# A decoder block on eight cores: x loaded in pairs of chunks, squares summed by VectorE, evictions issued right behind their products

### Which function is being tuned?

```python
D_MODEL, SEQ, MEM_LEN, H_MEM, MEM_HD = 1024, 512, 256, 4, 128
Q_LORA, KV_LORA, D_FF, EPS = 384, 256, 2816, 1e-6
# mixer, on xn = rmsnorm(x):
h = xn @ w_in                      # c_q 384, c_kv 256, k_rope 32, q_f, k_f, v_f 512 each, f_logit 8
q = rmsnorm(c_q) @ w_uq            # 8 heads, 64 + 32 (rope)
k_nope, v = rmsnorm(c_kv) @ w_ukv  # 8 heads, 64 + 64
o_mla = causal_attention(q, (k_nope, rope(k_rope)), v)
o_fox = causal_attention(q_f, k_f, v_f, bias = cumsum(log_sigmoid(f_logit + f_bias)))
h = x + concat(rmsnorm(o_mla), rmsnorm(o_fox)) @ w_out
# memory cross-attention
q = rmsnorm(h) @ w_mq ; k, v = rmsnorm(mem) @ w_mkv
h = h + softmax(q k' * MEM_HD**-0.5) v @ w_mo
# feed-forward
xn = rmsnorm(h)
h = h + (silu(xn @ w_gate) * (xn @ w_up)) @ w_down
out = rmsnorm(h)
```

### Which lines change?

- x is loaded in four transfers of two chunks, and the ckvf weights in four slabs of two pieces.
- VectorE adds the squares of x and of the memory, and scales the core's own columns in one instruction (before: GpSimd, eight). Squares of chunks 0 to 4 are made in the loop over x, the last three between kf0's products.
- In STEPS the evictions ("take") of uk, uv, mq, wom0 and mo0 stand right behind their products, "S", MLA, 0 stands behind mixT and ssq, and cq behind krT and ckv row.
- Products of zeros (3, 2 and 2) stand around MPV and moT; the opening ones are 16 for 14.
- resid is multiplied by the final gain as each half of down arrives; the last instruction multiplies by one value per row. The two halves of the output are stored from two queues.
- zeros_bf and mask_bf get memory of their own (they shared one place), which the later zeros products need.

```diff
@@ -45,7 +45,7 @@
-GEMMS = {"ckvf": (CKVF, KD, 1), "cq": (Q_LORA, KD, 2), "kf0": (256, KD, 4), "kf1": (256, KD, 4), "qf": (512, KD, 2),
+GEMMS = {"ckvf": (CKVF, KD, 2), "cq": (Q_LORA, KD, 2), "kf0": (256, KD, 4), "kf1": (256, KD, 4), "qf": (512, KD, 2),
...
@@ -87,27 +87,27 @@
-STEPS = [("warm",)]
+STEPS = [("constant", 0, 16)]
-    STEPS += [("x", _k)] + gemm("ckvf", _k, _k + 1)
-STEPS += [("x", KD)] + gemm("kf0", 0, 1) + take("ckvf") + gemm("kf0", 1, 2) + [("x stats",)] + gemm("kf0", 2, 3)
-STEPS += [("ckvT", 0), ("ckvT", 1)] + gemm("kf0", 3, 5) + [("x row",), ("forget",)] + gemm("kf0", 5, 6) + [("krT",)]
-STEPS += gemm("kf0", 6, 7) + [("ckv row",)] + gemm("kf0", 7) + gemm("kf1", 0, 1) + take("kf0") + [("forget log",)]
-STEPS += gemm("cq", 0, 4) + gemm("kf1", 1, 2) + gemm("cq", 4) + take("cq") + [("masks",)] + gemm("kf1", 2, 3)
-STEPS += [("forget halves",)] + gemm("kf1", 3, 4) + [("cqT",), ("cq sum",)] + gemm("qf", 0, 4) + gemm("kf1", 4, 5)
-STEPS += gemm("qf", 4) + take("qf") + gemm("kf1", 5, 6) + [("cum",)] + gemm("uq") + gemm("kf1", 6, 7) + [("qfT",)] + take("uq")
-STEPS += gemm("kf1", 7) + gemm("vf", 0, 1) + take("kf1") + [("qnT",), ("qrT",)] + gemm("vf", 1, 2) + [("S", FOX, 0)]
+    STEPS += [("x", _k)] + gemm("ckvf", _k, _k + 1) + ([("sq", _k - 3)] if _k >= 3 else [])
+STEPS += gemm("kf0", 0, 1) + take("ckvf") + gemm("kf0", 1, 2) + [("sq", 5)] + gemm("kf0", 2, 3) + [("ckvT", 0), ("ckvT", 1), ("sq", 6)]
+STEPS += gemm("kf0", 3, 4) + [("sq", 7)] + gemm("kf0", 4, 5) + [("x stats",)] + gemm("kf0", 5) + gemm("kf1", 0, 1) + [("x row",), ("own",)]
+STEPS += take("kf0") + [("forget",)] + gemm("kf1", 1, 2) + [("krT",), ("ckv row",)] + gemm("cq") + take("cq") + [("forget log",)]
+STEPS += gemm("kf1", 2, 3) + [("masks",)] + gemm("kf1", 3, 4) + [("forget halves",), ("cqT",), ("cq sum",)] + gemm("qf", 0, 4)
+STEPS += gemm("kf1", 4, 5) + gemm("qf", 4) + take("qf") + gemm("kf1", 5, 6) + [("cum",)] + gemm("uq") + take("uq") + gemm("kf1", 6, 7)
+STEPS += [("qfT",)] + gemm("kf1", 7) + take("kf1") + [("qnT",), ("qrT",)] + gemm("vf", 0, 2) + [("S", FOX, 0)]
-STEPS += [("mem", 1)] + gemm("vf", 6) + take("vf") + gemm("uk") + attend(FOX, 0) + [("PT", FOX, 2)] + attend(FOX, 1)
-STEPS += [("PT", FOX, 3), ("mem stats",)] + take("uk") + gemm("uv", 0, 1) + attend(FOX, 2) + attend(FOX, 3) + [("PV out", FOX)]
-STEPS += gemm("uv", 1) + [("mem row",), ("S", MLA, 0), ("mixT", FOX), ("ssq", FOX)] + take("uv") + gemm("wof", 0, 3) + [("S", MLA, 1)]
+STEPS += [("mem", 1)] + gemm("vf", 6) + take("vf") + gemm("uk") + take("uk") + attend(FOX, 0) + [("PT", FOX, 2)] + attend(FOX, 1)
+STEPS += [("PT", FOX, 3)] + gemm("uv", 0, 1) + attend(FOX, 2) + attend(FOX, 3) + [("PV out", FOX), ("mem stats",)] + gemm("uv", 1)
+STEPS += take("uv") + [("mixT", FOX), ("ssq", FOX), ("S", MLA, 0), ("mem row",)] + gemm("wof", 0, 3) + [("S", MLA, 1)]
-STEPS += [("PV out", MLA)] + gemm("mk", 3, 4) + [("mixT", MLA), ("ssq", MLA)] + gemm("mk", 4, 5) + gemm("wom0") + gemm("wom1")
-STEPS += take("wom0") + take("wom1") + gemm("mk", 5, 6) + [("hT", 0, 0)] + gemm("mk", 6, 7) + [("hT", 0, 1)] + gemm("mk", 7) + take("mk")
-STEPS += gemm("mq", 0, 4) + [("h sum", 0)] + gemm("mq", 4) + gemm("mv", 0, 1) + take("mq") + gemm("mv", 1, 2) + [("mqT",)]
-STEPS += gemm("mv", 2, 3) + [("MS",)] + gemm("mv", 3, 7) + [("MPT",)] + gemm("mv", 7) + take("mv") + [("MPV",), ("moT",)]
-STEPS += gemm("mo0") + gemm("mo1") + take("mo0") + [("hT", 1, 0)] + take("mo1")
+STEPS += [("PV out", MLA)] + gemm("mk", 3, 4) + [("mixT", MLA), ("ssq", MLA)] + gemm("mk", 4, 5) + gemm("wom0") + gemm("wom1", 0, 2)
+STEPS += take("wom0") + gemm("wom1", 2) + take("wom1") + [("hT", 0, 0)] + gemm("mk", 5, 6) + [("hT", 0, 1)] + gemm("mk", 6) + take("mk")
+STEPS += gemm("mq", 0, 4) + [("h sum", 0)] + gemm("mq", 4) + take("mq") + gemm("mv", 0, 2) + [("mqT",)]
+STEPS += gemm("mv", 2, 3) + [("MS",)] + gemm("mv", 3, 6) + [("MPT",)] + gemm("mv", 6) + take("mv")
+STEPS += [("constant", 1, 3), ("MPV",), ("constant", 2, 2), ("moT",), ("constant", 3, 2)]
+STEPS += gemm("mo0") + take("mo0") + gemm("mo1", 0, 2) + [("hT", 1, 0)] + gemm("mo1", 2) + take("mo1")
...
@@ -227,8 +229,8 @@
-X_RUNS = [(0, 1), (1, 2), (2, 4), (4, 6), (6, 8)]
-X_AHEAD = {("ckvf", 3): 3, ("ckvf", 5): 4}
+X_RUNS = [(0, 2), (2, 4), (4, 6), (6, 8)]
+X_AHEAD = {("ckvf", 2): 2, ("ckvf", 3): 3}
...
@@ -524,6 +525,10 @@
+        def store(queue, s):
+            queue.wait_ge(out_made, 1)
+            queue.dma_start(out[:, s * HALF:(s + 1) * HALF], out_rows[s * OWN:(s + 1) * OWN, :]).then_inc(stored, 16)
@@ -574,9 +579,7 @@
-            sp.wait_ge(out_made, 1)
-            for s in range(SIDES):
-                sp.dma_start(out[:, s * HALF:(s + 1) * HALF], out_rows[s * OWN:(s + 1) * OWN, :]).then_inc(stored, 16)
+            store(sp, 0)
...
@@ -599,31 +602,15 @@
-            def own(k):
-                pool.wait_ge(gains_loaded, 16)
-                pool.wait_ge(x_loaded[x_run(k)], 16)
-                pool.tensor_scalar(x_own[:, k, :], x_raw[:, k, 0:OWN], gain("mix", k), None, ALU.mult).then_inc(own_made, 1)
-                if kind == "x":
-                    k = step[1]
-                    if k < KD:
-                        own(k)
-                    if k > 1:
-                        pool.wait_ge(x_squared, k)
-                        if k > 2:
-                            pool.wait_ge(x_summed, k - 2)
-                        pool.tensor_tensor(acc[:, :], sq[:, 0, :] if k == 2 else acc[:, :], sq[:, (k - 1) % 2, :],
-                                           ALU.add).then_inc(x_summed, 1)
-                    if k == 4:
-                        pool.dma_start(pos_cols[:, :], a["pos_cols"]).then_inc(tables_loaded, 16)
-                        pool.dma_start(rope_tab[:, :, :, :], a["rope"]).then_inc(tables_loaded, 16)
-                        pool.dma_start(f_bias[:, :], a["forget_bias"].partition_broadcast(P)[:, 0, :]).then_inc(tables_loaded, 16)
-                    if k == KD:
-                        pool.dma_start(pos_row[:, :], a["pos_row"].partition_broadcast(P)[:, 0, :]).then_inc(tables_loaded, 16)
-                        pool.dma_start(rope_own[:, :, :], a["rope_own"]).then_inc(tables_loaded, 16)
+                if step == ("x", 0):
+                    pool.wait_ge(x_loaded[2], 16)
+                    pool.dma_start(pos_cols[:, :], a["pos_cols"]).then_inc(tables_loaded, 16)
+                    pool.dma_start(rope_tab[:, :, :, :], a["rope"]).then_inc(tables_loaded, 16)
+                    pool.dma_start(f_bias[:, :], a["forget_bias"].partition_broadcast(P)[:, 0, :]).then_inc(tables_loaded, 16)
+                    pool.dma_start(pos_row[:, :], a["pos_row"].partition_broadcast(P)[:, 0, :]).then_inc(tables_loaded, 16)
+                    pool.dma_start(rope_own[:, :, :], a["rope_own"]).then_inc(tables_loaded, 16)
...
@@ -672,15 +659,6 @@
-                elif kind == "mem":
-                    i = step[1]
-                    pool.wait_ge(mem_squared, i + 1)
-                    s = sq[:, :, :].rearrange("p a n -> p (a n)")
-                    link(pool.tensor_tensor(s[:, 0:HALF], s[:, 0:HALF], s[:, HALF:], ALU.add))
-                    pool.tensor_tensor(mem_acc[:, i, :], s[:, 0:MEM], s[:, MEM:HALF], ALU.add).then_inc(mem_summed, 1)
-                    if i:
-                        pool.wait_ge(mem_summed, i + 1)
-                        pool.tensor_tensor(mem_acc[:, 0, :], mem_acc[:, 0, :], mem_acc[:, 1, :], ALU.add).then_inc(mem_summed, 1)
...
@@ -729,22 +707,22 @@
                 return (0 if fam == FOX else PAIRS) + i
             act.dma_start(gains[:, :], a["gains"]).then_inc(gains_loaded, 16)
-            for i in range(3):
+            for i in range(2):
                 load_x(act, i)
             act.wait_ge(zeros_made, 1)
             act.activation(x_row[:, 0:1], zeros_bf[:, 0:1], ACT.Square)
             act.wait_ge(gains_loaded, 16)
             for at, step in enumerate(STEPS):
                 kind = step[0]
-                if kind == "x" and step[1] < KD:
+                if kind == "x":
                     k = step[1]
                     act.wait_ge(x_loaded[x_run(k)], 16)
                     act.activation(xt[:, k, 0, :], x_raw[:, k, :], ACT.Copy).then_inc(x_hi, 1)
                 for n in SPLITS_AT[at]:
                     split_piece(n)
-                if kind == "x" and step[1] > 0:
-                    k = step[1] - 1
+                if kind == "sq":
+                    k = step[1]
                     if k > 1:
                         act.wait_ge(x_summed, k - 1)
                     act.activation(sq[:, k % 2, :], x_raw[:, k, :], ACT.Square, scale=1.0 / 32).then_inc(x_squared, 1)
@@ -909,6 +887,8 @@
+            store(act, 1)
@@ -953,14 +933,28 @@
             for at, step in enumerate(STEPS):
                 kind = step[0]
-                if kind == "x" and step[1] < KD:
+                if kind == "x":
                     k = step[1]
                     dve.wait_ge(x_hi, k + 1)
```

(53 more changed lines are left out.)

### Where does the old version spend its time?

The page is one execution under the profiler, slowest core; times in us unless marked ns, Lnnn a source line. Parts: engine busy times, 40 slices in busy tenths (PEclk is TensorE's granted clock), DMA queues, the critical chain, the costliest instruction groups (busy, mean ns, idle before and its releaser), DMA issues.

```text
span 244.8 us, 4456 instructions; the slowest of 8 cores (240.7 to 244.8 us)
## 1 busy us (share of the span) xinstructions
PE 220.8 (90%) x1426; PEld 144.7 (59%) x1426; DVE 85.0 (35%) x152; ACT 76.4 (31%) x159; POOL 41.9 (17%) x73
## 2 busy tenths in 40 slices
PE   7568699999999999979599999997799999999990
PEld 2358588776586678767226978775533333456660
DVE  0358877443353665261405347321110100010001
ACT  2456665612443675112405324122103010000000
POOL 2149838612000305010000030100000000000000
PEclk9999999999999999979869999999999999999998
DMA  5999982279999479926657689999999999999601
GB/s 133 263 371 308 291 309 83 88 230 290 332 315 323 127 240 290 329 70 189 233 170 272 180 295 322 336 328 343 349 315 325 308 332 347 346 335 342 218 0 43
DMA packets 19445, 63.16 MB, mean 258 GB/s; under 512 B 2416, under 2 KB 3440, under 8 KB 19424
## 3 DMA queue, kind: packets, MB, share of 16 engines
q1 hardware_dynamic: 18448, 60.86, 75.8%
q0 software_dynamic: 400, 0.96, 1.5%
q10 hardware_dynamic: 576, 1.07, 1.5%
HBM read 62.62 MB, written 0.26 MB: 257 GB/s over the span
## 4 chain that ended last, share of the span: by engine, by line
PE 81%; DMA 5%; issue 4%; POOL 2%; DVE 2%; ACT 2%; SPq 1%; POOLq 0%; ACTq 0%; DVEq 0%
PE bank L1189 34%; PE bank L1181 12%; PE bank L1183 11%; PE bank L1182 11%; DMA w_raw<-in_w 5%; PE bank L1196 4%; PE bank L1419 2%; PE bank L1379 2%; POOL acc L618 1%; PE bank L1203 1%; POOL x_own L605 1%; PE bank L1390 1%; PE bank L1356 1%; PE bank L1386 1%; PE bank L1439 1%
## 5 line engine op out<-in xcount | busy, mean ns | idle before, releaser
L930 DVE SCALAR_TENSOR_TENSOR w_halves<-w_raw,gains,w_halves 128x512 fp32r<-128x512 f32 (+2 forms) x46 | 31.9, 701 | 23.9 <-ACT w_halves L720 23.8
L592 POOL TENSOR_TENSOR stat<-stat,neg_half 128x1 f32<-128x1 f32 (+3 forms) x9 | 7.2, 797 | 144.0 <-DVE stat L1148 94.2
L720 ACT ACTIVATE w_halves<-w_raw,gains 128x512 fp32r<-128x512 f32 (+2 forms) x46 | 27.4, 610 | 13.7 <-PE bank L1183 11.7
L1181 PE MATMUL bank<-w_halves,xt 128*128 128x296 f32 (+1 forms) x64 | 22.9, 358 | 8.1 <-DVE w_halves L930 8.1
L1183 PE MATMUL bank<-w_halves,xt 128*128 128x296 f32 (+1 forms) x64 | 22.0, 344 | 0.0
L1182 PE MATMUL bank<-w_halves,xt 128*128 128x296 f32 (+1 forms) x64 | 22.0, 344 | 0.0
L1181 PEld LDWEIGHTS bank<-w_halves,xt 128*128 128x128 f32 x64 | 12.0, 188 | 12.9 <-issue 11.7
L1189 PE MATMUL bank<-w_raw,h_t 128*64 128x512 f32 (+2 forms) x84 | 17.1, 526 | 0.0
L959 DVE TENSOR_TENSOR xt<-x_raw,xt 128x512 fp32r<-128x512 f32 x8 | 9.1, 1141 | 15.0 <-ACT xt L742 15.0
L1181 PE MATMUL bank<-xt,w_halves 128*128 128x512 f32 x32 | 13.6, 426 | 0.0
L1037 DVE SCALAR_TENSOR_TENSOR hidden<-bank,stat,silu 128x512 f32<-128x512 f32 (+1 forms) x3 | 2.1, 706 | 32.8 <-PE bank L1189 32.8
(11 more groups left out here) (251 smaller groups left out, 403.0 us busy)
## 6 DMA issues: line engine op xcount, KB each, us to landing
w_raw<-in_w SPq DMA_DIRECT2D x47, 512.0 KB, 7.8
late_x<-in_w SPq DMA_DIRECT2D x22, 512.0 KB, 8.5
w_raw<-in_w SPq DMA_DIRECT2D x13, 384.0 KB, 10.2
late_halves<-in_w SPq DMA_DIRECT2D x7, 512.0 KB, 12.5
late_mem<-in_w SPq DMA_DIRECT2D x6, 512.0 KB, 14.7
late_vm<-in_w SPq DMA_DIRECT2D x4, 512.0 KB, 9.2
w_raw<-in_w SPq DMA_DIRECT2D x8, 148.0 KB, 9.1
x_raw<-in_xt SPq DMA_DIRECT2D x2, 512.0 KB, 11.7
```

The source lines that it names most:

```text
L592: return pool.tensor_tensor(dst, src, neg_half[:, 0:src.shape[1]], ALU.pow)
L720: act.activation(halves(n)[0], raw(n), ACT.Copy, scale=gains[:, g:g + 1]).then_inc(w_hi, 1)
L930: dve.scalar_tensor_tensor(lo, raw(n), gains[:, g:g + 1], hi.bitcast(F32), ALU.mult, ALU.subtract).then_inc(w_lo, 1)
L1181: pe.matmul(dst, lhs[0], rhs[0], start=first, stop=False, skip_group_check=True)
```

### What were the times without the change?

| | before |
|---|---|
| time, median (range) of 3 runs | 248.95 us (246.13 to 249.12) |
| profiled execution: time, span of the slowest core (core 0) | 246.65 us, 244.8 us |
| PE busy, DVE busy, ACT busy, POOL busy | 220.8, 85.0, 76.4, 41.9 us |
| mean DMA rate, HBM bytes read | 257 GB/s, 62.62 MB |
| PE waits for w_halves (L1181) | 8.1 us, 8 times, longest 2.7 |
| twelve products of the second x chunk, first start to last start | 1.57 us (12.74 to 14.31) |
| DVE split of a weight piece (L930, 128x296) at 7.46 us, GpSimd idle | 0.52 us |
| PE waits for vm (L1189 <- ACT L781), km (L1181 <- DVE L981) | 2.6 us, 1.7 us, once each |
| PE waits around the memory's output: mv (L1009), mo_nat (L1158), mo_t (L903), then h_t (L1141) | 1.1, 0.7, 0.8, 0.9 us |
| PE busy and granted clock, 36 to 48 us | 12.00 of 12 us, 1.00 |
| PE busy and granted clock, 168 to 176 us | 5.41 of 8 us, 1.00 |
| DMA share, 144 to 224 us | 0.92 to 1.02 |
| DMA share, 224 to 236 us | 0.53 |
| last pass of DVE (L1165, 128x512, two sources) | 0.75 us |

### What was expected?

The prediction took TensorE to bound the kernel, busy for 220.8 of 244.8 us. Its terms, 2.5 + 5 + 0.8 + 0.5 = 8.8 us, were taken as 8.5, giving 240.5 us, range 236 to 246 us.

### Did it help?

The kernel now needs 5.9% more time.

The kernel after takes 261.75 us (median of 8 runs, 260.72 to 276.99) against 246.45 us for the kernel before (median of 10 runs beside them, 245.33 to 249.68): the ratio is 1.059, 95% interval 1.051 to 1.067. Every run of the kernel after took longer than every run of the kernel before, so it is slower on this chip. The profiled execution took 261.9 us with a span of 260.4 us.

What follows compares the result with a forecast made beforehand.

Steps and rivals of the forecast that it cites:

- TensorE bounds the kernel: Whole kernel: TensorE is busy for 220.8 of 244.8 us; the change acts where it is not, or not at full clock.
- First stretch: Loop over x: with GpSimd out, a chunk takes 1.7 to 2.0 us instead of 2.22; 2.5 us gained.
- the three additions moved behind the loop should hide: Behind the loop over x: the moved additions of squares cost nothing, as TensorE is full from 36 to 48 us.
- Full busy slices: Behind the loop over x: TensorE full from 36 to 48 us, given as why the three moved additions should hide.
- Middle: From 105 to 129 us: early uk and uv evictions and later MLA scores remove over half of some 8 us; 5 us.
- End: Output: two store queues halve the 1.18 us issue, and the last VectorE pass (0.75 us) becomes one-source; 0.8 us gained.
- Around the memory's output: Moving hT between the mo1 products saves about 0.5 us; constant products only fill waits of 0.7 to 1.1 us: nothing.
- The strongest other way: VectorE delays splits and evictions, a new wait drops the middle's clock, weights cap the rest: 250 us; chance of slower 0.05.

### Why was the prediction wrong?

A gain of 8.5 us to 240.5 us was forecast, and 261.75 us was measured against 246.45. The main cause of the measured outcome is the clock. On the chip of the result at least one pair of cores had a mean granted clock of 0.80 to 0.87 in each of the 15 listed executions of the kernel after. In the profiled one cores 0 to 3 held 0.81 from 24 to 184 us and took 257 to 260 us, while cores 4 to 7, with the same program and a mean clock of 0.96 to 0.99, took 234 to 242. The slowest core is the time. What the lower clock cost can be read from two of these cores: the first products on x came at 13.0 us on core 0 and at 12.8 on core 5, and core 0 ended 17.2 us later (259.0 and 241.8). Without it the kernel would have taken about 244.5 us there (an estimate: 261.75 less 17.2). That the kernel is not slow by its instructions was shown by running it unchanged on another chip: three of four executions kept their clock and took 243.2 to 244.2 us, 0.986 of the kernel before there (interval 0.981 to 0.990); the fourth took 276.1 us with two pairs of cores low. So about 17 of the 21 us of the miss are the clock, and the rest is that the change by itself gains 2 to 4 us and not 8.5.

The value 0.81 agrees with what the Trainium skill says in "TensorE: Matmul & The Clock Gate", section "Seeing it yourself": a limiter on peak current takes a whole die to 13/16 of the clock once three of its cores run dense matmuls. The trace agrees with the value (13/16 is 0.8125) and with the common drop of one die's four cores. It does not agree with "the whole die" in all executions: in one, cores 0 and 1 had means of 0.862 while cores 2 and 3 had 0.988 and 0.969; there it goes by pairs. Nor does it with the three cores in the profiled execution itself, where all four cores of the other die were as busy and ran at 1.00 from 18 to 36 us.

Point by point:

- **"TensorE bounds the kernel", read at full clock.** The sum took the clock of the profile before, 1.00 outside some short dips, as given for the kernel after as well, and put a clock lowered over most of the kernel at nothing. This is the step that failed, and it outweighs all others: with TensorE 70.7 of 72 us busy from 60 to 132 us, there is no slack that could take up a lower clock, and the stretch from the first FOX attention scores to the first product of uk (the weight of the MLA keys) took 25.4 us at 0.81 and 21.8 at 1.00.
- **What lowers the clock stays open.** Two traits of the kernel after were tried. One is the long pause before the first product on x: in the profiled execution it was 2.7 to 6.7 us on the cores that fell and 2.4 to 5.0 on those that did not. A kernel with this pause (the change behind the first FOX scores, with paired loads) took 238.6 us and no core fell in 4 executions, on a chip where the kernel before had a low pair (two neighbouring cores over 250 us, at mean clocks of 0.80 to 0.93) in 2 of 7. The other is the gapless products in the loop over x: all eight cores had them in the profiled execution and four fell, and two kernels with them, one in the old order and one with the sums on GpSimd, had no low pair in 16 executions, on a chip where the kernel before had one in 1 of 15. On a third chip the kernel before had one in 6 of 7. So the chip has a large part in it. That the new first stretch as a whole adds to it is neither shown nor excluded: on the two chips where low pairs were common, kernels with its squares and order had one in 5 of 17 executions, those with the old ones and the rest of the change in 0 of 8, which is too few to tell. What on the first chip kept the kernel before at its clock and not the kernel after was not found, as no experiment ran on a chip known to be that one.
- **First stretch, foreseen as 2.5 us gained, cost about 5.** The durations were right: with GpSimd out, VectorE's subtraction of x took 0.68 us for 1.42 and the addition 0.68 as estimated, and the last product of the loop over x began at 23.4 to 28.9 us over the cores (unchanged kernel after, second chip) for 28.6 to 30.6 before. That this gain needs the additions off GpSimd was not shown, though: with them back on GpSimd in the new order, the subtraction took 1.36 to 1.43 us again, but for the last three chunks only (before: for the last five), and the last product still began at 23.9 to 28.6 us. In that order only four additions are left beside the loop, and GpSimd's scalings of the own columns are gone. What failed is "the three additions moved behind the loop should hide". Squares 5 to 7, and with them the statistic of x, came between the products of kf0 (the first half of the FOX keys), and the forget gate's step behind kf0's eviction; TensorE then waited 1.3 us for the sum and 2.7 to 3.1 us for kr_rot (the rotated key part of MLA), and on some cores its clock fell after these pauses. The cores reached the first FOX scores at 72.0 to 81.2 us, for 73.6 to 75.5 before: the slowest core lost over 5 us. With everything of the change behind that point and paired loads, but the old squares and order, the kernel took 238.55 us, the whole change 243.86 on the same chip. On another chip the old order alone, with the sums still on VectorE, gave 239.4 us and the new order with the sums on GpSimd 244.5 (the unchanged kernel after did not run there; 0.969 and 0.991 of the kernel before, where the whole change had 0.986): the order costs it, not VectorE's work.
- **Full busy slices were read as a cushion.** TensorE was full from 36 to 48 us before, and the prediction took this as room for moved work. Its order left little to spare, though: kr_rot was done at 41.4 us and its transposes began at 41.97, so that value could come half a microsecond later on that core and no more.
- **Middle, foreseen as 5 us, held or was larger.** With the change behind the first FOX scores alone the kernel took 238.6 us, with no wait for km or vm. From the first uk product to the first product of the memory queries the cores took 51.6 to 54.3 us before and 46.8 with that change, 4.8 to 7.5 less; in the measured execution of the whole change, cores 4 to 7 took 46.9. The cause was the foreseen one: from 60 to 132 us TensorE was busy for 67.4 to 67.7 us at clocks of 0.93 to 0.98 before, and for 70.6 at 1.00 in the unchanged kernel after on the second chip.
- **End, foreseen as 0.8 us, gave about 0.4.** The last pass took 0.48 us for 0.75 and the two stores were issued side by side:

```profile
230.54 0.48 DVE L1171 TENSOR_SCALAR out_rows<-out_rows,stat 128x512 f32<-128x512 f32 x1 [0.86 <-POOL stat L595]
231.10 0.54 SPq L531 DMA_DIRECT2D out<-out_rows  x1
231.11 0.56 ACTq L531 DMA_DIRECT2D out<-out_rows  x1
```

From the last addition to resid to the end of the span were 6.6 us before (238.20 to 244.8) and 6.2 after (227.90 to 234.1). Both are core 0, the second of the unchanged kernel after on the second chip, and so are the lines. The gain is half of the 0.8 us; where the rest stayed was not tried.
- **Around the memory's output, foreseen as 0.5 us for moving hT and nothing for the products of zeros, gave about 0.9.** From the first product of the memory queries to the end the cores took 93.5 us before and 92.2 in the unchanged kernel after on the second chip; 0.4 of the 1.3 are the end's. The four waits there (for mv, mo_nat, mo_t and h_t) fell from 3.5 us to 0.7, in part because products of zeros fill the time. Which of the two edits earned it was not separated.
- **The strongest other way** named a new wait behind VectorE's work, a dropped clock in the middle and weights as a cap, at 250 us. New waits and a lower clock came, but the waits from the order, in the first stretch, and the clock in another form and size. The weights did not bind: among TensorE's waits none for them shows behind the loop over x.

### What carries over to other kernels?

Where all eight cores keep TensorE busy, a forecast in which every term is time on TensorE needs a second look at the clock: list the clocks of all cores in all executions, of both kernels, on more than one chip, before a cause is named, since here one kernel was 6% slower than the other on one chip and 1.5% faster on another. When work is moved behind a loop, follow the value that it ends in (here the statistic) to the first product that waits for it, rather than ask whether the engine has room. The slowest of eight cores decides: here waits of 1.3 and 3 us, which only some cores turned into a lower clock, widened their spans from 234.9 to 236.8 us to 232.9 to 242.0.

### What did the runs show of the hardware?

- A granted clock of 0.81 held for 160 us (24 to 184 us) on four cores of one die. It began on all four within 22.8 to 23.2 us, wherever each was in the program, and ended on each as its last three-matmul product ended (181.95 us on core 2, 183.88 on core 0). Behind it stood plain float32 products on 64 rows, at 1.00 though TensorE was as busy (39.06 of 40 us); short runs of such products earlier had not ended it, and what does was not tried.
- At 0.81 the 128x512 products of this stretch began every 0.263 us, at 1.00 every 0.227: 1.16 times, and not the 1.23 that the ratio of the clocks gives. The stretch of 25.4 us for 21.8 has the same 1.16.
- It went by pairs of cores in other executions, and its frequency differed between chips: the kernel before had a low pair in 6 of 7, 2 of 7 and 1 of 15 executions on three chips. Both kernels with the change behind the first FOX scores and the old squares and order had none in 8 executions on the two chips where the kernel before beside them had 8 in 14; that the pauses in its middle play a part in it is possible and was not tried by itself. Its low pairs on these two chips had mean clocks of 0.91 to 0.93, those of the kernel after and its close variants mostly 0.87: if the low level was 0.81 there too, it held about half as long (an estimate from the means; no such execution was profiled).
- The subtraction of two 128x512 float32 operands on VectorE took 1.35 to 1.43 us with GpSimd adding or scaling beside it and 0.69 without. The Trainium skill states in "SBUF — State Buffer", section "🔬 SBUF: two separate sides", that the two engines share a port pair, and that an operation of VectorE with two SBUF inputs and one of GpSimd that reads SBUF shut each other out of it; the two durations agree with that.
